# Splitting the next expert's weights on VectorE alone, behind the products

**Profiler page.** One profiled execution on the slowest core, in us unless ns is written; L12 is line 12 of the kernel. 1 busy time (PEld: TensorE's weight loads), 2 busy tenths in 40 slices (PEclk: granted clock), 3 DMA queues, 4 the chain that ended last, 5 costly groups with the idle time before them and its releaser, 6 DMA issues. The chain is left out here.

```text
span 2786.0 us, 36615 instructions
## 1 busy us (share of the span) xinstructions
PE 2450.4 (88%) x11884; PEld 1890.7 (68%) x11885; DVE 1427.0 (51%) x1973; ACT 1046.2 (38%) x1271; POOL 625.0 (22%) x515
## 2 busy tenths in 40 slices
PE   7678689789999999999999999488999999988891
PEld 5466567578857886688758884467777677767671
DVE  6767375544333443334334333667546655567664
ACT  4423232232222222122212221146556556656553
POOL 4811101000000000000000000264554544555451
PEclk9889799899999999999989999589999999999995
DMA  8752736253352335233523344368788787888777
GB/s 247 262 212 98 268 133 217 78 163 94 95 186 87 95 94 183 84 101 96 171 94 94 94 122 153 130 229 278 251 272 298 230 297 252 282 268 286 263 230 264
DMA packets 360698, 511.91 MB, mean 184 GB/s; under 512 B 31884, under 2 KB 215440, under 8 KB 360656
## 3 DMA queue, kind: packets, MB, share of 16 engines
q1 hardware_dynamic: 344192, 454.50, 47.7%
q0 software_dynamic: 16464, 56.90, 8.1%
HBM read 426.66 MB, written 84.68 MB: 184 GB/s over the span
## 5 line engine op out<-in xcount | busy, mean ns | idle before, releaser
L1420 PE MATMUL mrgps<-xn_hi,w_hi 128*128 128x512 f32 x1024 | 404.7, 395 | 10.4 <-DVE w_lo L1489 10.4
L1420 PE MATMUL mrgps<-xn_lo,w_hi 128*128 128x512 f32 x1024 | 403.3, 394 | 0.0
L1420 PE MATMUL mrgps<-xn_hi,w_lo 128*128 128x512 f32 x1024 | 403.0, 394 | 0.0
L1796 DVE TENSOR_TENSOR w_lo<-w_raw,w_hi 128x2048 fp32r<-128x2048 f32 x125 | 367.2, 2979 | 36.1 <-ACT w_hi L1787 33.4
L1801 POOL TENSOR_TENSOR w_lo<-w_raw,w_hi 128x1024 fp32r<-128x1024 f32 x128 | 317.7, 2935 | 0.0
L1603 POOL IOTA io_g<- 128x4 f32 x1 | 0.1, 144 | 1185.2 <-POOLq L1218 1185.2
L1371 ACT ACTIVATE gt<-mrgps,mb 128x512 f32<-128x512 f32 x128 | 88.3, 690 | 449.4 <-PE mrgps L1420 449.4
L1489 DVE TENSOR_TENSOR w_lo<-w_raw,w_hi 128x1280 fp32r<-128x1280 f32 x129 | 192.6, 1493 | 123.9 <-ACT w_hi L1354 122.1
L1946 PE MATMUL exps<-w_hi,xT_hi 128*128 128x256 f32 (+1 forms) x768 | 248.9, 324 | 4.2 <-POOL w_lo L1796 2.3
L686 PE MATMUL mixps<-xn_hi,win_hi 128*128 128x512 f32 x448 | 187.5, 418 | 68.9 <-DVE xn_lo L864 22.9
L1946 PE MATMUL exps<-w_lo,xT_hi 128*128 128x256 f32 (+1 forms) x768 | 246.9, 321 | 0.0
(11 more groups left out here) (403 smaller groups left out, 4208.4 us busy)
## 6 DMA issues: line engine op xcount, KB each, us to landing
w_raw<-in_expert_w_dram SPq DMA_DIRECT2D x128, 1024.0 KB, 9.2
w_raw<-in_merge_gate_w_dram SPq DMA_DIRECT2D x132, 512.0 KB, 4.1
w_raw<-in_expert_w_dram SPq DMA_DIRECT2D x32, 2048.0 KB
win_hi<-w_in_parts SPq DMA_DIRECT2D x42, 512.0 KB, 3.9
win_lo<-w_in_parts SPq DMA_DIRECT2D x42, 512.0 KB, 5.2
w_raw<-in_branch_w_dram SPq DMA_DIRECT2D x132, 128.0 KB, 4.0
w_raw<-in_x_dram SPq DMA_DIRECT2D x16, 512.0 KB, 11.0
xr<-in_x_dram SPq DMA_DIRECT2D x16, 512.0 KB, 4.6
```

Source lines behind the costliest of these rows:

```text
L1420: last = pe.matmul(bank[:], w[:, k % 2, kk], x, start=(kk == w_tiles[0] and j == 0), stop=(kk == w_tiles[-1] and j == 2))
L1796: eng.tensor_tensor(self.lo13[:, i], self.raw13[:, i], self.hi13[:, i].bitcast(F32), ALU.subtract).then_inc(self.split13, 1)
```

**Old kernel.**

| quantity | value |
|---|---|
| median of 3 runs | 2787.8 us |
| profiled execution | 2787.99 us, span 2786.0 us |
| TensorE busy | 2450.4 us (88%) |
| VectorE busy | 1427.0 us (51%) |
| ScalarE busy | 1046.2 us (38%) |
| GpSimd busy | 625.0 us (22%) |
| VectorE's 128x2048 low parts of w1 and w3 | 125 records, mean 2979 ns |
| GpSimd's 128x1024 low parts of w2 | 128 records, mean 2935 ns |

**Reference program.**

```python
def expert_block(args):
    xb, e = args
    h = jax.nn.silu(xb @ w1[e]) * (xb @ w3[e])
    return h @ w2[e]
ys = lax.map(expert_block, (xs, block_e)).reshape(n_rows, d).astype(jnp.float32) * buf_w[:, None]
out = jnp.zeros((t_tok, d), jnp.float32).at[buf_tok].add(ys)
```

**Patch.** VectorE no longer splits the first piece of w1 between the gate and the gated products; it splits all four pieces of w1 and w3 after the last low part of the block's own rows, and then the four pieces of w2. GpSimd splits no weights in the loop (it still does for the first expert, ahead of it).

```diff
             def one(g, e, split):
                 gather(g + 2)
                 add_rows(g, P)
-                if split:
-                    wt.write_low2(pool, pool.snap(e + 1))
...
             def one(g, e, split):
                 nxt = dve.snap(e + 1) if split else None
                 gate(g)
-                if nxt is not None:
-                    dve.wait_ge(wt.split13, nxt * 4)
-                    dve.sem_inc(passed, 1)
-                    wt.write_low13(dve, nxt, 0)
                 gate_up(g, 0)
                 gate_up(g, 1)
                 dve.sem_inc(half_gate_d, 2)
...
                 low_h(g, 1)
                 if nxt is not None:
-                    for i in range(1, 4):
+                    dve.wait_ge(wt.split13, nxt * 4)
+                    dve.sem_inc(passed, 1)
+                    for i in range(4):
                         wt.write_low13(dve, nxt, i)
+                    dve.wait_ge(wt.split2, nxt * 4)
+                    dve.sem_inc(passed, 1)
+                    wt.write_low2(dve, nxt)
```

**Effect.** Change in run time: +0.65%.

The changed kernel takes 2805.7 us (median of 4 runs, 2801.2 to 2808.4) against 2787.7 us before. The ratio is 1.0065 with a 95% interval of 1.0048 to 1.0083, so it is slower, by 18 us. The profiled execution took 2808.39 us, its span is 2806.4 us. Two large effects largely cancel, and they lie in two kinds of experts. The table adds up, from TensorE's timeline, the time from the first product of one expert to the first product of the next.

The account below looks back on a forecast made before the run. TensorE was taken to set the expert loop's pace, except where it waits for VectorE's gated rows. 80 us lost at half blocks against 70 won elsewhere made it about 10 us slower, 2798 us, range 2758 to 2828.

Parts of the forecast that it names:

- the loss at the half blocks: Experts with a half block: TensorE gets gated rows later, 16 times 4.1 us is 65, with slower resumption say 80 us.
- the gain: Experts without a half block: TensorE's waits for VectorE's gated rows go, returning 66 to 90 us, counted as 65 to 80.
- the 70 us in the sum: Time won in experts without a half block, as entered in the total against 80 us lost.
- such waits: TensorE's 5.5 us stops for gated rows in experts without a half block: 12 counted, 66.0 us in all.
- The faster experts: Experts without a half block would ask for 6 MB of weights every 19 us instead of 26, near the transfers' limit.
- The wait at a half block: TensorE gets the half block's first gated rows about 4.1 us later, as VectorE is busy until about 2226.4 us.
- 80 in the likely case: Total lost at 16 half blocks: 65 us of waits plus up to 2 us each for slower resumption.
- the slow resumption: TensorE after its wait at a half block: restarts slowly, as in the other experts, up to 2 us more each.
- The shorter pause: Half blocks: it costs no clock; with other experts at product pace, 90 won against 65 lost, 2763 us; faster: chance 0.32.

**Why the prediction was right, and which terms it mis-sized.**

The main cause, outright: the split of w2 on VectorE now stands in front of the half block's gating in VectorE's program order. It keeps VectorE busy for 4.6 us more, TensorE waits 4.0 us at most of the 17 half blocks (69.5 us in all), and resumes at a granted clock of 0.50, the lower of its two levels (1.2 GHz). With w2 alone put back on GpSimd the kernel took 2733.0 us instead of 2805.7, and the experts with a half block 31.6 us in the mean instead of 37.6 (31.2 before the change).

- The direction held, and the reason for it: two effects of like size, of which the loss at the half blocks is the larger. Forecast was 2798 us, measured 2805.7. That the total came so close is in part luck: the loss was 29 us larger than its likely value and the gain 13.5 us larger than the 70 us in the sum, and the two misses partly cancel.
- The gain was put at 65 to 80 us for experts without a half block. It was 79.1 us in 13 of them and 4.4 in the first, 83.5 together, as there were 14 such waits and not 12. The cause was as said: GpSimd and VectorE did not split at the same time. That the collision made the wait, and not the place of the piece, a run shows: with only w2 moved and the first piece still in front of the gated rows, the piece took 2.29 us instead of 8.29 and these experts 18.9 us instead of 26.1. By the Trainium skill, page "SBUF — State Buffer", section "SBUF: two separate sides", VectorE with two SBUF inputs and a GpSimd instruction that reads SBUF exclude each other for a whole instruction. The trace agrees: in the kernel before, VectorE's piece, begun at 1928.2 us, ended at 1936.5, 2.2 us after the last of GpSimd's four pieces of w2 (1934.3), and without GpSimd's pieces it took 2.29 us in all. It was kept out not for one instruction alone: GpSimd's next two pieces, recorded from 1929.1 to 1934.3, went ahead of it.
- The faster experts were said to come near what the transfers give. That shows in 4 of the 13, which take 21.5 to 24.3 us; the others take 18.6 to 19.0. In all four ScalarE waits 3.2 us for the transfer of w2 and then 1.6 for one of w1, and from 1860 us on 45.7 us in all for weights, where in the kernel before it waits for none of them there.
- The wait at a half block was put at 4.1 us from 4 pieces of about 1.12 us. Measured 3.96 us in most, and four pieces in 4.6 us.
- The step that missed in size is the loss as a whole, "80 in the likely case", measured 109.0. The waits were 69.5 us (65 was said, for 16 half blocks; there are 17). The rest is the slow resumption. It was put at up to 2 us each and counted with about 1; measured is (109.0 - 69.5) / 17 = 2.3 us at each, and TensorE's busy time in such an expert rises from 31.2 to 33.5 us in most. After a pause of 3.96 us the following transposes took 0.69 and 1.92 us instead of 0.44 and 1.04. The shorter pause was hoped to be cheap; it cost as much as the longer one, 5.5 us in the kernel before, which cost about 2.
- Unforeseen, though hidden in the changed kernel: had the split of w2 been nearly free, the half blocks would still have waited 2.6 us. With only an eighth of w2's low parts written the kernel took 2769.8 us, since VectorE's sequencer, which issues its instructions, passes to the next expert only after its wait for w2's last high part; with the branch and two loads of block counts the gating began 3.5 us after that part at one such half block.

The two halves of the change don't add up. All pieces of w1 and w3 behind the products alone gives 2733.0 us, w2 on VectorE alone 2753.4, both together 2805.7; the kernel with neither took 2785.9 beside the first two and 2787.7 beside the last. Each alone already frees the experts without a half block, which take 21.5 and 18.9 us instead of 26.1 (20.0 with both), so this gain is had only once. And each uses up the gap that VectorE has in front of a half block: the first nearly fits into it (31.6 us an expert against 31.2 before), the second overruns it by some 2.6 us of wait (34.9), both together by 4 (37.6).

**What to carry to other kernels.**

When work moves to an idle engine, look at its busy share at the tightest place and not at the mean: VectorE is 53% busy, and what counted was the gap between the split and the next gating, in the variant of the block with the shortest products in front. Ask also what the last wait in a loop body is: here the loop's own step behind it, 2.1 to 3.3 us on VectorE, was hidden only while instructions issued earlier still ran. And a pause on TensorE is to be priced with its slow resumption, here 6.4 us for one of 4.

**What was unexpected of the hardware.**

- A pause of 2.6 us on TensorE sometimes costs clock and sometimes not: with w2 alone on VectorE and such a pause, seven experts with a half block cost exactly their wait (33.8 us an expert) and five others 35.3 us with the same wait. In the seven the transposes after it take 0.44 us; in three of the five they take 0.69, in the other two the clock falls a little later. Of the 13 pauses of 3.96 us in the changed kernel, 12 cost 2.3 to 2.6 us and one 1.6.
- A load of one block count into VectorE's registers took 1.1 to 1.55 us at 12 of the 32 experts of the changed kernel, and about 0.3 us at every expert but the first of the kernel before, where long pieces were also running. There GpSimd's own load of this count took 0.9 to 1.3 us at 18 of the 32. Why they differ was not tried.
